# Decode attention with a running maximum, page group by page group, between the projection tiles

### What is the reference?

```python
m = jax.nn.silu(c) @ w_ada + b_ada                    # six shifts, scales and gates
h = rmsnorm(x, g_mix) * (1 + sc1) + sh1
q, k, v, z, xbc, dt_raw = jnp.split(h @ w_in, SPLITS, axis=-1)

def _online_step(carry, s, v):                        # per page of the sampled sequence
    m, l, acc = carry
    m_new = jnp.maximum(m, jnp.max(s, axis=-1))
    alpha = jnp.exp(m - m_new)
    p = jnp.exp(s - m_new[..., None])
    l = l * alpha + jnp.sum(p, axis=-1)
    acc = acc * alpha[..., None] + jnp.einsum('bhjqk,bkhe->bhjqe', p, v.astype(F32))
    return (m_new, l, acc)

att = diff_combine(attend(q, k, v))                   # two softmaxes per head, subtracted, normed
xbc_act = silu(causal_conv(xbc))
ssd, h_T = ssd_scan(xbc_act, dt, A, h0)               # state-space part, gated by z, normed
x = x + ga1 * (jnp.concatenate([att, ssd], -1) @ w_out)
h2 = rmsnorm(x, g_ffn) * (1 + sc2) + sh2
x = x + ga2 * (relu(h2 @ w_up) ** 2 @ w_down)
y = rmsnorm(x, g_final)
```

### What was edited?

Each K item now ends in probabilities: the group's maximum joins a running one, ScalarE takes the exponential straight from the bank, and a factor exp(old maximum - new maximum) is kept. The item pt turns the probabilities, pv multiplies them with the values of the same group, and VectorE scales the sum so far and adds. Key and value pages have one buffer each and are gathered in turn. Projection tiles are computed in halves of 260 columns, each in one of two banks. The state-space items and most of the prompt attention stand in MIDDLE. The ring has six places, and five more that open as the mixer's arrays come free. The outputs k and v and the final states are stored earlier, from other queues. Shift and scale of the second norm are kept per feature and applied after the transposes.

```diff
-SLOTS = 5
+SLOTS = 6
...
 MIDDLE = [
     ("dt", 0), ("x", 0), ("ada", 8), ("ada", 9), ("x", 1), ("own", "q"), ("mod", 4), ("dt_sum", 0), ("ada", 10), ("turn_q", 0), ("dt_sum", 1),
-    ("x", 2), ("ada", 11), ("K", 0), ("dt_sum", 2), ("x", 3), ("mod", 5), ("turn_t", 0), ("ada", 12), ("K", 1), ("ada", 13), ("x", 4), ("mod", 6),
-    ("ada", 14), ("K", 2), ("x", 5), ("ada", 15), ("conv", 5), ("K", 3), ("own", "C"), ("mod", 7), ("ada", 16), ("K", 4), ("ada", 17),
-    ("own", "z"), ("turn_c", 0), ("mod", 8), ("ada", 18), ("k", 0), ("ada", 19), ("K", 5), ("k", 1), ("mod", 9), ("ada", 20),
-    ("ada", 21), ("K", 6), ("k", 2), ("mod", 10), ("ada", 22), ("ada", 23), ("K", 7), ("k", 3), ("mod", 11), ("new", 0),
-    ("exp", 0), ("v", 0), ("att", 0), ("pv", 0), ("exp", 1), ("v", 1), ("turn_v", 0), ("exp", 2), ("att", 1), ("pv", 1), ("exp", 3), ("exp", 4),
-    ("v", 2), ("att_w", 0), ("att_t", 0), ("turn_v", 1), ("att", 2), ("pv", 2), ("v", 3), ("pv", 3), ("att_w", 1), ("att_t", 1), ("turn_v", 2),
+    ("x", 2), ("ada", 11), ("dt_sum", 2), ("mod", 5), ("x", 3), ("turn_t", 0), ("ada", 12), ("K", 0), ("own", "C"), ("ada", 13), ("pt", 0),
+    ("mod", 6), ("turn_c", 0), ("pv", 0), ("x", 4), ("K", 1), ("ada", 14), ("ada", 15), ("pt", 1), ("x", 5), ("mod", 7), ("pv", 1), ("conv", 5),
+    ("cfm", 0), ("K", 2), ("ada", 16), ("ada", 17), ("pt", 2), ("own", "z"), ("pv", 2), ("mod", 8), ("tok", 0), ("K", 3), ("ada", 18), ("prep", 0),
+    ("z", 0), ("tok", 1), ("pt", 3), ("k", 0), ("pv", 3), ("K", 4), ("ada", 19), ("tok", 2), ("pt", 4), ("mod", 9), ("k", 1), ("pv", 4), ("tok", 3),
+    ("K", 5), ("ada", 20), ("att", 0), ("pt", 5), ("tok", 4), ("k", 2), ("pv", 5), ("ada", 21), ("att_w", 0), ("K", 6), ("seg", 0), ("att", 1),
+    ("mod", 10), ("pt", 6), ("decay", 0), ("k", 3), ("pv", 6), ("ada", 22), ("K", 7), ("ada", 23), ("att_w", 1), ("state", 0), ("pt", 7),
+    ("v", 0), ("mod", 11), ("pv", 7), ("y", 0), ("K", 8), ("att_t", 0), ("turn_v", 0), ("att", 2), ("gate", 0),
+    ("v", 1), ("split", 0), ("pt", 8), ("add", 0), ("att_t", 1), ("turn_v", 1), ("att", 3), ("squares", 0), ("ssd", 0),
+    ("v", 2), ("att_w", 2), ("split", 1), ("att_v", 0), ("att_t", 2), ("turn_v", 2), ("store", 0), ("att_v", 1), ("att_w", 3), ("att_t", 3),
+    ("split", 2), ("gain", 0), ("v", 3),
 ]
 
 MIXERS = [
-    ("tok", 0), ("tok", 1), ("att", 3), ("att_w", 2), ("pv", 4), ("tok", 2), ("tok", 3), ("turn_v", 3), ("tok", 4), ("att_w", 3), ("pv", 5), ("att_v", 0),
-    ("att_t", 2), ("z", 0), ("seg", 0), ("att_v", 1), ("att_t", 3), ("decay", 0), ("pv", 6), ("state", 0), ("turn_vs", 0), ("split", 0), ("split", 1),
-    ("att_v", 2), ("y", 0), ("pv", 7), ("att_v", 3), ("gate", 0), ("pv", 8), ("squares", 0), ("pv", 9), ("o", 0), ("ssd", 0), ("mix", 1), ("split", 2),
-    ("norm", 0), ("split", 3), ("out_s", 0), ("mix", 0), ("low", 3), ("gain", 0), ("out_s", 1), ("out_s", 2), ("out_s", 3),
+    ("turn_v", 3), ("split", 3), ("att_v", 2), ("turn_vs", 0), ("mix", 1), ("att_v", 3), ("pv", 8), ("out_s", 0), ("o", 0), ("low", 3),
+    ("out_s", 1), ("norm", 0), ("out_s", 2), ("out_s", 3), ("mix", 0),
...
-HIGH = [0, 1, 4] + [s % 2 for s in range(LATE - 3)] + [(1, 0, 2, 3)[e % 4] for e in range(len(WIDE) - LATE)]
+HIGH = [(0, 1, 4)[s % 3] for s in range(LATE - 2)] + [1, 0] + [(1, 2, 3, 0)[e % 4] for e in range(len(WIDE) - LATE)]
...
+WIDER = {SLOTS: ("add", 0), SLOTS + 1: ("mix", 1), SLOTS + 2: ("att_v", 3), SLOTS + 3: ("out_s", 0), SLOTS + 4: ("o", 0)}
+SPARE = SLOTS + 5
...
+BANK5 = [i for i in MIDDLE + MIXERS if i[0] in ("K", "att")]
+BANK6 = [i for i in MIDDLE + MIXERS if i[0] in ("mod", "pv")]
...
+FILLS = [(i, h) for i in PROJ for h in range(1 if i[0] == "own" else 2)]
...
             for g in range(2 * GROUPS):
-
-                if g >= 2:
-                    pool.wait_ge(S("pages_used"), g - 1)
-                src = a["pages_k"] if g < GROUPS else a["pages_v"]
+                n, kv = g // 2, "kv"[g % 2]
+                if n:
+                    pool.wait_ge(S(f"{kv}_used"), n)
                 for q in range(IP):
-                    page = g % GROUPS * IP + q
-                    pool.indirect_dma_start(pages[:, g % 2, q * TP:(q + 1) * TP], None, src,
+                    page = n * IP + q
+                    pool.indirect_dma_start(pages[:, g % 2, q * TP:(q + 1) * TP], None, a[f"pages_{kv}"],
                                             bass.IndirectOffsetOnAxis(idx[:, page:page + 1], 0))\
-                        .then_inc(S(f"pages_loaded{g % 2}"), 16)
+                        .then_inc(S(f"{kv}_loaded"), 16)
                 if g == 1:
...
+            def feat_half(item, half, w, c0):
+
+                b = free_bank(item, half)
+                for f in range(KT):
+                    for k, (w_, x) in enumerate(three(w, (hh, hl))):
+                        ins = mm(b[:, 0:HF], w_[:, f, c0:c0 + P], x[:, f, half * HF:(half + 1) * HF],
+                                 start=f == 0 and k == 0, stop=f == KT - 1 and k == 2)
...
+                last = IP - 1 if g < GROUPS else 0
+                for q in range(last + 1):
                     for h in range(H):
                         m = P if g < GROUPS else DT
-                        v_ = pages[:, g % 2, q * TP + h * VD:q * TP + (h + 1) * VD] if g < GROUPS else vs[:, h * VD:(h + 1) * VD]
-                        ins = mm(bk[6][32 * h:32 * h + 32, 0:VD], pT[0:m, g % 2, q * P + 32 * h:q * P + 32 * h + 32], v_,
-                                 start=(g == 0 and q == 0), stop=(g == GROUPS))
-                ins.then_inc(S("pages_used") if g < GROUPS else S("o_ps"), 1)
+                        v_ = pages[:, 1, q * TP + h * VD:q * TP + (h + 1) * VD] if g < GROUPS else vs[:, h * VD:(h + 1) * VD]
+                        ins = mm(bk[6][32 * h:32 * h + 32, 0:VD], dpT[0:m, q * P + 32 * h:q * P + 32 * h + 32], v_,
+                                 start=(q == 0), stop=(q == last))
+                ins.then_inc(S("v_used") if g < GROUPS else S("o_ps"), 1)
...
+                elif kind == "pt":
+
+                    pe.wait_ge(S("p_ready"), n + 1)
+                    b = turn_bank(item)
+                    if n < GROUPS:
+                        for q in range(IP):
+                            ins = tr(b[:, q * P:(q + 1) * P], dp[:, q * P:(q + 1) * P], ident)
+                    else:
+                        ins = tr(b[0:DT, 0:P], dp[:, 0:DT], ident)
+                    ins.then_inc(S("turn_ps"), 1)
                 elif kind == "pv":
-
-                    if n <= GROUPS:
-                        pe.wait_ge(S("exp_done"), n // 2 + 1 if n < GROUPS else 5)
-                        b = turn_bank(item)
-                        if n < GROUPS:
-                            for q in range(IP):
-                                ins = tr(b[:, q * P:(q + 1) * P], sc[:, (IP * n + q) * P:(IP * n + q + 1) * P], ident)
-                        else:
-                            ins = tr(b[0:DT, 0:P], sc[:, NK:NK + DT], ident)
-                        ins.then_inc(S("turn_ps"), 1)
-                    if n == 1:
-
-                        pe.wait_ge(S("mod_sb"), 8)
-                    if n:
-                        values(n - 1)
+                    after6(item)
+                    values(n)
...
+                elif kind == "add":
+
+                    pe.wait_ge(S("y_gated"), 1)
+                    for k, (r0, m) in enumerate(((0, OWNP), (OWNP, DT))):
+                        for g in range(GR):
+                            cols = slice(g * 256, (g + 1) * 256)
+                            ins = mm(bk[2 + k][:, cols], btk[r0:r0 + m, 4, g * NS:(g + 1) * NS], xwo[r0:r0 + m, cols],
+                                     start=True, stop=True)
+                    ins.then_inc(S("add_ps"), 1)
...
-            for k, (r0, m) in enumerate(((0, OWNP), (OWNP, DT))):
-                for g in range(GR):
-                    cols = slice(g * 256, (g + 1) * 256)
-                    ins = mm(bk[2 + k][:, cols], btk[r0:r0 + m, 4, g * NS:(g + 1) * NS], xwo[r0:r0 + m, cols],
-                             start=True, stop=True)
-            ins.then_inc(S("add_ps"), 1)
...
-                    A(modbc[:, n // 2 - 2, n % 2 * TP:(n % 2 + 1) * TP], bk[6][0:OWN, :], ACT.Copy).then_inc(S("mod_sb"), 1)
+                    if 6 <= n < 10:
+                        ins = A(mod2[:, 4 * (n - 6):4 * (n - 5), :], bk[6][:, 0:8].rearrange("p (t m) -> p t m", m=2), ACT.Copy)
+                    else:
+                        ins = A(gates[n // 10][:, n % 2 * TP:(n % 2 + 1) * TP], bk[6][0:OWN, :], ACT.Copy)
+                    ins.then_inc(S("bank6_read"), 1)
...
+                    act.wait_ge(S("m_run"), n + 1)
+                    new_m = small[:, M_NM + n + 1:M_NM + n + 2]
+                    total = small[:, M_DP + n % 2:M_DP + n % 2 + 1]
+                    if n < GROUPS - 1:
+                        A(dp, bk[5][:, :], ACT.Exp, bias=new_m, accum_out=total).then_inc(S("bank5_read"), 1)
+                    else:
```

(102 more changed lines are left out.)

424 lines of the change are left out of this document (215 added, 209 removed).

### What does the profiler show before the change?

One profiled execution on the slowest core, in us unless ns is written; L12 is line 12 of the kernel. 1 busy time (PEld: TensorE's weight loads), 2 busy tenths in 40 slices (PEclk: granted clock), 3 DMA queues, 4 the chain that ended last, 5 costly groups with the idle time before them and its releaser, 6 DMA issues.

```text
span 403.0 us, 7559 instructions; the slowest of 8 cores (390.7 to 403.0 us)
## 1 busy us (share of the span) xinstructions
PE 338.3 (84%) x2862; PEld 277.6 (69%) x2862; DVE 231.4 (57%) x335; ACT 177.0 (44%) x239; POOL 103.6 (26%) x91
## 2 busy tenths in 40 slices
PE   1966799889996959999999499847619999999993
PEld 0723368767673758668888377537519999999992
DVE  2036566678776343126323512965779877869872
ACT  1413244415465243134532225050436788786740
POOL 1000584004456504431035433530711000000000
PEclk9985669999999869999999956966858999999997
DMA  7999998697979992898438941540823999999900
GB/s 194 305 338 341 320 324 214 206 311 249 295 288 309 331 361 109 248 358 310 185 106 213 278 149 28 190 202 2 332 85 107 337 338 328 328 345 340 424 18 29
DMA packets 18582, 98.49 MB, mean 244 GB/s; under 512 B 3735, under 2 KB 3996, under 8 KB 9076
## 3 DMA queue, kind: packets, MB, share of 16 engines
q1 hardware_dynamic: 12708, 79.98, 57.8%
q0 software_dynamic: 5840, 18.04, 15.1%
HBM read 96.87 MB, written 1.14 MB: 243 GB/s over the span
## 4 chain that ended last, share of the span: by engine, by line
PE 63%; DMA 14%; DVE 12%; issue 5%; ACT 3%; SPq 1%; POOL 1%; DVEq 0%; ACTq 0%; POOLq 0%
PE bank L537 26%; DMA ring<-in_weights 11%; PE bank L529 10%; PE bank L530 9%; PE bank L473 4%; DMA pages<-in_pages_v,idx 3%; PE bank L558 2%; ACT arena L819 2%; PE bank L647 1%; DVE arena L1383 1%; DVE ring_r L320 1%; DVE arena L1399 1%; PE bank L736 1%; PE bank L507 1%; PE bank L690 1%
## 5 line engine op out<-in xcount | busy, mean ns | idle before, releaser
L537 PE MATMUL bank<-high_r,arena_r 128*72 128x256 f32 (+1 forms) x352 | 68.4, 296 | 4.4 <-DVE arena_r L1129 2.6
L529 PE MATMUL bank<-arena_r,high_r 128*128 128x260 f32 x224 | 60.7, 292 | 6.7 <-DVE ring_r L320 6.7
L537 PE MATMUL bank<-ring_r,arena_r 128*72 128x256 f32 (+1 forms) x224 | 65.5, 292 | 0.0
L320 DVE TENSOR_TENSOR ring_r<-ring,high_r 128x2048 fp32r<-128x2048 f32 x21 | 51.7, 2467 | 23.0 <-ACT high_r L310 23.0
L530 PE MATMUL bank<-arena_r,high_r 128*128 128x260 f32 x224 | 59.2, 286 | 0.0
L310 ACT ACTIVATE high_r<-ring 128x2048 fp32r<-128x2048 f32 x24 | 45.6, 1908 | 29.8 <-DMA ring<-in_weights 20.6
L439 POOL DMA_INDIRECT pages<-in_pages_k,idx x32 | 39.5, 1236 | 67.6 <-PE bank L647 60.7
L537 PEld LDWEIGHTS bank<-high_r,arena_r 128*72 128x72 f32 (+1 forms) x352 | 48.6, 152 | 6.1 <-issue 6.1
L537 PE MATMUL bank<-pages_r,arena_r 128*72 128x256 f32 x288 | 52.0, 282 | 0.0
L529 PEld LDWEIGHTS bank<-arena_r,high_r 128*128 128x128 f32 x224 | 43.0, 192 | 12.2 <-issue 12.1
L819 ACT ACTIVATE arena<-bank 128x260 f32<-128x260 f32 (+8 forms) x54 | 23.7, 473 | 52.7 <-PE bank L530 24.5
(11 more groups left out here) (253 smaller groups left out, 558.3 us busy)
## 6 DMA issues: line engine op xcount, KB each, us to landing
ring<-in_weights SPq DMA_DIRECT2D x56, 1024.0 KB, 12.1
arena<-in_weights SPq DMA_DIRECT2D x12, 1024.0 KB, 10.3
vtk<-in_weights SPq DMA_DIRECT2D x4, 1024.0 KB, 18.3
arena<-in_x_feat SPq DMA_DIRECT2D x2, 1040.0 KB, 8.7
arena<-in_gains SPq DMA_DIRECT2D x2, 288.0 KB
pages<-in_pages_k,idx POOLq DMA_INDIRECT x32, 9.1
pages<-in_pages_v,idx POOLq DMA_INDIRECT x32, 5.2
near<-bias_table POOLq DMA_DIRECT2D x2, 192.0 KB, 6.4
```

Of the source, the lines that this page charges most:

```text
L320: unit.tensor_tensor(slot_r(n), slot(n), high_of(s)[0], ALU.subtract).then_inc(lowered(n)[0], 1)
L529: mm(b0[0:m, 0:HF], w_[:, f, c0:c0 + m], x[:, f, 0:HF], start=st, stop=en)
L537: ins = mm(out, x_[:, f, m0:m0 + m], w_[:, j, :], start=start and j == 0 and k == 0, stop=stop and j == len(fs) - 1 and k == 2)
```

### What were the times without the change?

| what | us |
|---|---|
| time, median of 3 runs (lowest, highest) | 404.94 (404.16, 405.31) |
| time of the profiled execution | 404.58 |
| its span on the slowest core, and the range of the 8 cores | 403.0 (390.7 to 403.0) |
| TensorE busy | 338.3 (84%) |
| VectorE busy | 231.4 (57%) |
| ScalarE busy | 177.0 (44%) |
| GpSimd busy | 103.6 (26%) |
| share of the chain of waits on TensorE | 63% |
| share of the chain on DMA | 14% |
| moved by DMA | 98.49 MB, mean 244 GB/s |

### Faster or slower?

Slower: a run takes 11.4% more time than it did.

The changed kernel takes 450.56 us (median of 4 runs, 449.6 to 450.9), the kernel before beside it 404.55 us: a ratio of 1.1142, 95% interval 1.1085 to 1.1199. It is 46 us slower.

What follows compares the result with a forecast made beforehand. TensorE was taken to set the time where the change acts. From 404.9 us, minus 22 for the mixer, minus 3 after it, plus 8 for stalls between tiles gave 388 us, range 376 to 402.

Steps and rivals of the forecast that it cites:

- TensorE bounds this part, and the stretch behind the last value tile shrinks: From 95 to 302 us TensorE sets the time; work moved between the tiles shortens the stretch after the last value tile.
- That 59 us of mixer become 37, minus 22: From 216 to 275 us: 16 us stay behind the last value tile, 30 us become about 21 between tiles: minus 22.
- I put 8 us on stalls between the tiles: Between the projection tiles: half banks filled in turn and page chains over one key and one value buffer cost 8 us.
- the clock, which I had as a gain of 9 us: Moved TensorE work: 30 us at about 0.72 of the clock need about 21 us between tiles at full clock.
- The half banks: Projection tiles fill single half banks in turn; named among the causes of the 8 us of stalls, without its own size.
- Value pages have room beside the weights: Between the tiles: DMA engines moved 256 GB/s at a share of 0.77, which leaves room for value pages.
- The way to the other side: Before the last value tile, 8.4 MB of value pages crowd out weights: 421 us at worst, 410 otherwise; slower 0.14.
- Minus 3 behind it: After the mixer: the 4.81 us row operation at L1399 goes, feature-wise shift and scale add some 2 us: minus 3.

Runs made afterwards that it cites:

- the respaced kernel: Changed kernel with two lines of MIDDLE rearranged so that small products stand further behind the items feeding them, all pages gathered: 447.22 us, ratio 1.1027.
- the one whose gathers nobody reads: Changed kernel in the wider order, ring of five places, computing on page group 0 only; groups 1 to 7 still gathered into an unread buffer: 431.74 us, ratio 1.0793.

### Why was the prediction wrong?

**The main cause.** The kernel became 46 us slower because TensorE, which sets the time between the first projection tile and the end of the last value tile (the middle), idles there 43.6 us instead of 12.3 us, and runs the rest at a mean granted clock of 0.859 (0.876 on six of the eight cores) instead of 0.953; only 3.3 us of idle time were won behind the last value tile. The work itself is unchanged, 191 us at full clock in both kernels. The added idle time has two sources, which cover for each other: small products placed right behind the chain of engines that feeds them, and page gathers with one buffer for keys and one for values. Reordering alone took the time from 450.6 to 447.2 us, leaving out seven of eight gathers alone to 425.5 us, both to 414.0 us, a wider order with these gathers left out to 409.1 us, and the same wider order with all gathers to 452.8 us.

**TensorE bounds this part, and the stretch behind the last value tile shrinks: right.** I put 43 us less for the mixer and 3 for the second norm. On the slowest cores it went from 86.4 to 43.0 us.

**That 59 us of mixer become 37, minus 22: wrong.** I took 30 us of work at a clock of 0.72 to cost 21 us at full clock between tiles. The middle's work grew by 49 us: 34 us were moved, and the lower clock stretched them and the 155 us already there. The gain needed a stretch that stays busy while work is added to it. The idle time that I meant to win was not there either: behind the last value tile TensorE waited 26.5 us before, and about 20 us of it belong to the serial end (the norm, the output projection, the second norm), which the change leaves alone. The kernel before, run with seven of eight page gathers left out, still idled 20.7 us there, and the changed kernel idles 23.2. What could be won was the wait for value pages, 10.4 us on the chain of waits of the slowest core but 5.4 us of idle time of its TensorE.

**"I put 8 us on stalls between the tiles": this step failed, and with it the clock.** Measured: 31.3 us more idle time on the mean of the cores, 23 us over the term; and the clock, which I had as a gain of 9 us, cost 15 us. Behind the last value tile and in the second norm I had 16 us of idle time go, and only 3 us went. These three misses, 23, 24 and 13 us, make up the distance between a forecast 17 us below the kernel before and a mean span 43 us above it. The places of the stalls were named (the chain of reduce, exponential, transpose and copy; one buffer per kind), but sized without asking how many microseconds of other TensorE work stand between the item that starts a chain and the one that needs it. The lists of items show it: mod 5 directly behind its slot waited 6.2 us, mod 6 behind one turn of probabilities and its own slot 4.2 us, pt 1 behind two modulation slots 3.6 us, pv 1 directly behind mod 7 3.2 us. The half banks, also named, cost 0.7 us ahead of the first x tile (the second projection tile) on most cores and 4.6 and 5.6 us on cores 7 and 5. There ScalarE's copy that empties the first bank began only at 61.6 and 62.0 us. In the kernel before it began late on the same two cores (61.7 and 60.2 us), but the tile had banks of its own and did not wait.

**Value pages have room beside the weights: right for the bytes, wrong for the time.** Waits for weights vanished and the DMA share of the middle fell to 0.59. But a gather starts only when the group before it is used. In the kernel with its items spaced widest, all gathers together made the middle 37 us longer, 21 us of it because compute and gather wait for each other. The other 16 us come with the traffic: 25 us on the four cores where TensorE pauses without a wait (last section), 2 us on cores 6 and 7. A second buffer for keys alone made it 13 us shorter.

**The way to the other side** (weights crowded out, 410 to 421 us) had the side and not the mechanism, and was too small by 30 us. Its lower end does not follow from its terms: with half of the 33 us of transfer, 8 us of stalls and the 25 us of gain the sum is 404, not 410.

**Minus 3 behind it: wrong in size.** The 4.81 us row operation went, but little of that time was its own. The same operation on the other half took 0.69 us; this one ran from 289.76 to 294.57 us beside a GpSimd subtraction of a weight slot that ended at 294.01 us. In the changed kernel two such subtractions stand there as before. Beside them run two additions, 4.26 us from 329.68 us and 3.02 us from 335.55 us, where it was one addition and the row operation; and the shift and scale took 2.1 us, as forecast:

```profile
328.87 4.78 POOL L338 TENSOR_TENSOR ring_r<-ring,high_r 128x2048 fp32r<-128x2048 f32 x1 [13.36 <-ACT high_r L328]
333.62 4.67 POOL L338 TENSOR_TENSOR arena_r<-arena,pages_r 128x2048 fp32r<-128x2048 f32 x1
```

Earlier, a VectorE operation on one element per partition that the new end of the page chain needs took 7 us, beside two more such subtractions:

```profile
307.99 7.05 DVE L1330 SCALAR_TENSOR_TENSOR small<-small 128x1 f32<-128x1 f32 x1
```

```profile
305.92 9.09 POOL L338 TENSOR_TENSOR ring_r<-ring,pages_r 128x2048 fp32r<-128x2048 f32 x2
```

The same line takes 0.21 us in the middle. TensorE's wait for the scaled sum over the page groups (o_sb) grew from 2.7 to 6.3 us with it. Of this the Trainium skill, page "SBUF — State Buffer", section "SBUF: two separate sides", says that VectorE with two SBUF inputs and GpSimd take turns on one pair of ports, and whoever starts first keeps it for the whole instruction. By that rule the trace agrees: the small operation ended at 315.04 us, as the second subtraction did (315.01 us). Why it didn't come in between the two is not shown here.

The clock is told by the rows. Behind the 5.6 us wait on core 5 the first x tile took 8.26 us at a granted clock of 0.69 (it began at 0.50, the level of 1.2 GHz); the next one, behind busy TensorE, took 6.04 us at 1.00 (start:end, length, busy times of the engines, granted clock, DMA share, GB/s):

```profile
62.58:70.84 8.26, 8.26 (x52) 8.13 (x56) 0.43 (x1) 0.22 (x1) 3.09 (x6) 0.69 0.98 271
73.35:79.46 6.11, 6.04 (x50) 5.83 (x48) 6.01 (x5) 2.63 (x2) 0.00 (x0) 1.00 0.89 311
```

The Trainium skill, page "TensorE: Matmul & The Clock Gate", section "What's actually happening", states that an idle TensorE falls to its lower clock of 1.2 GHz; the trace agrees. In the kernels with less and less idle time (43.6, 33.3, 27.4, 25.0 us) the clock of the middle rose from 0.859 through 0.904 and 0.927 to 0.938. But the sum of idle time doesn't set the clock alone: the two reordered kernels with all gathers idle 46.6 and 51.4 us, more than the changed kernel, at 0.876 and 0.877, as high as on six of its cores. That gaps lower the clock was shown with gaps of all kinds removed at once, not for each alone.

**What stays open.** With seven of eight gathers left out and a wider order the kernel took 409.1 us, the kernel before with the same gathers left out 387.5 us; 17 us of the difference between their mean spans are idle time in the middle. Whether an order exists that removes it was not tried.

### What carries over to other kernels?

Work moved from a stage with idle time into a stage that TensorE fills is not hidden, it is only paid elsewhere; what can be won is the idle time that really leaves, so split the old stage's waits into those that go with the moved work and those of the serial end that stays. In a list that all engines walk in order, put between the item that starts a chain and the one that needs it at least the chain's own length of other TensorE work, counting what the helping engines still have ahead of it in the list. When two causes of waiting lie side by side, remove both before judging either: here the order was worth 3 us with the gather in place and 11 us without it. And a VectorE operation that shrinks to 0.7 us away from GpSimd's work is no 4.8 us to be won: the next operation takes its place beside GpSimd.

### What was not expected?

On the four cores of one die, TensorE stopped inside projection tiles, where the program has no wait. Matmuls of one tile on core 5 of the changed kernel:

```profile
182.86 0.28 PE L574 MATMUL bank<-arena_r,vtk_r 128*128 128x260 f32 x1 [0.63 <-issue]
184.33 0.28 PE L574 MATMUL bank<-arena_r,ring_r 128*128 128x260 f32 x1 [1.19 <-issue]
185.77 0.40 PE L574 MATMUL bank<-arena_r,vtk_r 128*128 128x260 f32 x2 [1.17 <-issue]
```

With the clock that fell behind them, this tile took 11.6 us instead of 6.0. Such gaps summed to 7 to 13 us on cores 4 to 7 and to under 0.5 us on cores 0 to 3. In the respaced kernel and in the one whose gathers nobody reads, they were on cores 0 to 3 (9 to 17 us). In both kernels, as in the changed one, the slowest core was on the die with the gaps. They begin at the end of a row of eight gathers issued without a pause (here from 174.7 to 184.3 us) and are at most 5 us on any core when the pages are gathered once, mostly under 2; on core 1 of the changed kernel, on the other die, such a row from 216.1 us on brought none. The late start of ScalarE's first copy, told above, was on the die with the gaps in every kernel that had them. That the gaps hang on the gathers is shown by this, how is not.
